# A two-layer decoder trunk on one core: the column sums of a norm's modulation, the routing's small steps and some waits are moved

**Trace summary.** The page is one execution under the profiler, slowest core; times in us unless marked ns, Lnnn a source line. Parts: engine busy times, 40 slices in busy tenths (PEclk is TensorE's granted clock), DMA queues, the critical chain, the costliest instruction groups (busy, mean ns, idle before and its releaser), DMA issues.

```text
span 1562.7 us, 22953 instructions
## 1 busy us (share of the span) xinstructions
PE 1513.3 (97%) x7335; PEld 1253.3 (80%) x7335; DVE 1335.3 (85%) x1510; ACT 1119.2 (72%) x1430; POOL 35.6 (2%) x47
## 2 busy tenths in 40 slices
PE   5989999999999988999999999999999999999997
PEld 3888788888788867888888888888888888888885
DVE  6898888787657768989989999989999999999997
ACT  2666644444456676888888888788788888888875
POOL 2000000000000001000000000000000000000100
PEclk9999999999989999999999999999999999999999
DMA  9976799999444538999999999999999999999990
GB/s 356 392 280 216 246 354 330 330 321 338 153 114 158 148 102 273 394 396 394 393 392 372 392 375 373 393 379 370 393 378 371 393 378 373 390 360 377 397 378 29
DMA packets 214308, 506.01 MB, mean 324 GB/s; under 512 B 16962, under 2 KB 17220, under 8 KB 214244
## 3 DMA queue, kind: packets, MB, share of 16 engines
q1 hardware_dynamic: 207072, 485.55, 85.5%
q0 software_dynamic: 4224, 13.75, 2.4%
q10 hardware_dynamic: 2948, 5.90, 1.0%
HBM read 498.05 MB, written 7.09 MB: 323 GB/s over the span
## 4 chain that ended last, share of the span: by engine, by line
PE 88%; DVE 6%; ACT 3%; issue 2%; DMA 1%; SPq 0%; ACTq 0%; DVEq 0%
PE PS L1624 27%; PE PS L1626 27%; PE PS L1625 27%; PE PS L1629 3%; PE PS L1956 2%; DVE w_lo L1001 2%; DMA raw<-in_ada_w 1%; ACT w_hi L560 1%; ACT area L649 1%; DVE grow L1053 1%; DVE area L1093 1%; PE PS L2061 0%; SPq L420 0%; ACT xn L610 0%; ACT area L750 0%
## 5 line engine op out<-in xcount | busy, mean ns | idle before, releaser
L1001 DVE TENSOR_TENSOR w_lo<-raw,w_hi 128x1024 fp32r<-128x1024 f32 x604 | 722.6, 1222 | 123.8 <-ACT w_hi L560 108.3
L560 ACT ACTIVATE w_hi<-raw 128x1024 fp32r<-128x1024 f32 x604 | 629.7, 1058 | 235.4 <-PE PS L1626 221.8
L1624 PE MATMUL PS<-w_hi,hT_hi 128*128 128x512 f32 x1280 | 505.2, 395 | 8.2 <-DVE area L1093 4.0
L1626 PE MATMUL PS<-w_hi,hT_lo 128*128 128x512 f32 x1280 | 499.7, 390 | 0.0
L1625 PE MATMUL PS<-w_lo,hT_hi 128*128 128x512 f32 x1280 | 499.4, 390 | 0.0
L1624 PEld LDWEIGHTS PS<-w_hi,hT_hi 128*128 128x128 f32 x1280 | 241.2, 188 | 60.7 <-DVE area L1093 4.6
L1001 DVE TENSOR_TENSOR w_lo<-area,w_hi 128x1024 fp32r<-128x1024 f32 x224 | 266.5, 1221 | 22.3 <-ACT w_hi L560 17.4
L1626 PEld LDWEIGHTS PS<-w_hi,hT_lo 128*128 128x128 f32 x1280 | 241.0, 188 | 50.8
L1625 PEld LDWEIGHTS PS<-w_lo,hT_hi 128*128 128x128 f32 x1280 | 241.3, 189 | 49.3 <-issue 0.7
L560 ACT ACTIVATE w_hi<-area 128x1024 fp32r<-128x1024 f32 x224 | 233.2, 1060 | 32.6 <-PE PS L1626 32.4
L1624 PE MATMUL PS<-w_hi,sT_hi 128*128 128x512 f32 x560 | 223.7, 399 | 2.1 <-DVE w_lo L1001 2.1
(11 more groups left out here) (236 smaller groups left out, 1027.6 us busy)
## 6 DMA issues: line engine op xcount, KB each, us to landing
raw<-in_moe_w SPq DMA_DIRECT2D x448, 512.0 KB, 6.2
area<-in_moe_w SPq DMA_DIRECT2D x224, 512.0 KB, 6.0
raw<-in_ada_w SPq DMA_DIRECT2D x96, 512.0 KB, 6.1
raw<-in_ffn_w SPq DMA_DIRECT2D x84, 512.0 KB, 5.2
raw<-in_w_in SPq DMA_DIRECT2D x56, 512.0 KB, 6.1
raw<-in_w_out SPq DMA_DIRECT2D x16, 512.0 KB, 3.7
ye_rows_dram<-area ACTq DMA_DIRECT2D x8, 512.0 KB, 6.7
grow<-in_ada_b POOLq DMA_DIRECT2D x4, 512.0 KB, 7.3
```

The costliest lines, as they stand in the source:

```text
L560: nc.scalar.activation(w_hi[:, w % SPLIT, :], src, ACT.Copy).then_inc(sem("hi_ready"), 1)
L1001: nc.vector.tensor_tensor(w_lo[:, w % SPLIT, :], src, w_hi[:, w % SPLIT, :], ALU.subtract).then_inc(sem("raw_used"), 1)
L1624: nc.tensor.matmul(dst, a_hi, b_hi, start=start, stop=False, skip_group_check=True)
L1626: return nc.tensor.matmul(dst, a_lo, b_hi, start=False, stop=stop, skip_group_check=True)
```

**Starting point.**

| | before |
|---|---|
| median of 3 runs | 1562.98 us |
| profiled execution | 1564.49 us, span 1562.7 us |
| TensorE matmuls busy | 1513.3 us (97%) |
| VectorE busy | 1335.3 us (85%) |
| ScalarE busy | 1119.2 us (72%) |
| GpSimd busy | 35.6 us (2%) |
| granted TensorE clock, mean | 0.988 |
| chain that ended last | PE 88%, DVE 6%, ACT 3%, issue 2%, DMA 1% |

**Computes.**

```python
for i in range(DEPTH):                       # DEPTH = 2, D = 1024
    mod = silu(c) @ ada_w[i] + ada_b[i]      # 1 x 6144
    sh1, sc1, g1, sh2, sc2, g2 = jnp.split(mod, 6, axis=-1)
    h = rmsnorm(x, norm_g[i, 0]) * (1.0 + sc1) + sh1
    mixed = mixer(h @ w_in[i])               # diff. attention (4 heads) | mLSTM (4 heads)
    x = x + g1 * rmsnorm(mixed @ w_out[i], norm_g[i, 1])
    h = rmsnorm(x, norm_g[i, 2]) * (1.0 + sc2) + sh2
    if i % 2 == 0:
        y = (silu(h @ ffn_w1[0]) * (h @ ffn_w3[0])) @ ffn_w2[0]          # 1024 -> 3584 -> 1024
    else:
        gates = top2_softmax(h @ router_w[0])                            # 8 experts
        y = sum(gates[:, e] * swiglu(h, moe_w1[0, e], moe_w3[0, e], moe_w2[0, e]) for e in range(8))
    x = x + g2 * rmsnorm(y, norm_g[i, 3])
```

**Change tried.**

- The columns of pieces 6 to 9 of layer 1 (shift and scale of its second norm) are no longer taken at the change of layers. GpSimd copies their sums out of the shared area (`kept_sums`), and TensorE adds them behind the last product of layer 1's mixer, ahead of the transposes.
- In the scaling of layer 1's second norm, VectorE takes every other pair of row blocks (`split_last`).
- The first normalised rows are written by ScalarE; VectorE only inverts the root, between two ada tiles. GpSimd's store and reload of the attention bias waits for the first modulation (`ada_taken` 4).
- `slot_places` goes from VectorE to GpSimd, and `router_rest` to the last expert.
- Waits: `last_down` waits for each weight quarter at its first use; `keep_busy` counts change at several places; `gate_chain` comes at s == 11; some semaphores are merged.

```diff
+        kept_sums = {6: part(12288, D), 8: grow[:, 1, :]}
...
             pool.wait_ge(sem("bias_rows_copied"), 1)
+            pool.wait_ge(sem("ada_taken"), 4)
             pool.dma_start(scratch[:, :, :].rearrange("h p n -> p h n"), brows).then_inc(sem("bias_stored"), 16)
...
             gw_load(pool, 2)
+            pool.wait_ge(sem("late_cols_summed"), 1)
+            pool.wait_ge(sem("x_added"), 4 * NT)
+            nc.gpsimd.tensor_copy(kept_sums[8], late_sum(8)).then_inc(sem("sums_moved"), 1)
             stabilisers(1)
+            pool.wait_ge(sem("late_rows_taken"), 6)
+            nc.gpsimd.tensor_copy(kept_sums[6], late_sum(6)).then_inc(sem("sums_moved"), 1)
...
+            slot_places()
             pool.wait_ge(sem("rows_stored"), 16 * NT)
-            pool.wait_ge(sem("list_zeroed"), 16)
-            pool.wait_ge(sem("places_ready"), 1)
...
+            def split_last(banks):
+                act.wait_ge(sem("late_cols_taken"), 2)
+                for b in range(4):
+                    turns[0] += 1
+                    t = turns[0]
+                    if b % 2 == 0:
+                        act.wait_ge(sem("turned"), t)
+                        act.wait_ge(sem("hT_lo_done"), t - 2)
+                        for j in range(2):
+                            k = 2 * b + j
+                            ins = nc.scalar.activation(htmp[:, 0, j * S:(j + 1) * S], PS[:, banks[b], j * S:(j + 1) * S],
+                                                       ACT.Identity, bias=modcol[:, 24 + k:25 + k], scale=modA[:, 1, k:k + 1])
+                        after(ins)
+                    else:
+                        act.wait_ge(sem("odd_rows"), b // 2 + 1)
+                    nc.scalar.activation(hT_hi[:, 2 * b:2 * b + 2, :], htmp[:, b % 2, :].rearrange("p (k n) -> p k n", k=2),
+                                         ACT.Copy).then_inc(sem("hT_hi_done"), 1)
...
+            for i in range(NT):
+                act.wait_ge(sem("x_inverted"), i + 1)
+                for half in (slice(0, NC), slice(NC, D)):
+                    nc.scalar.activation(xn[:, i, half], xs[:, i, half], ACT.Copy, scale=small[:, 4 + i:5 + i]
+                                         ).then_inc(sem("xn_ready"), 1)
...
+                dve.wait_ge(sem("late_cols_taken"), 2)
+                odd_rows(1)
+                lo_rows(0)
+                lo_rows(1)
+                dve.wait_ge(sem("hT_lo_done"), turns[0] + 2)
+                odd_rows(3)
+                lo_rows(2)
+                lo_rows(3)
...
                 for q in range(AHEAD, PASS_Q):
                     extras(ps, q)
-                    if last and q == 4:
+                    if last and q == 10:
+                        router_rest()
+                    if last and q == 12:
...
             first_rows()
-            router_rest()
-            slot_places()
...
                 def meanwhile():
-                    keep_busy(3 if l else 2)
-
+                    keep_busy(1)
+
+                pe.wait_ge(sem("x_added"), 8 * l + 2)
                 if l == 0:
-                    pe.wait_ge(sem("x_added"), 2)
                     for n in range(6, 10):
                         ins = ada_reduce(n)
                     ins.then_inc(sem("ada_summed"), 1)
+                else:
+                    pe.wait_ge(sem("sums_moved"), 2)
+                    for n in range(6, 10):
+                        ins = columns(kept_sums[n // 2 * 2][:, (n % 2) * NC:(n % 2 + 1) * NC], PS[:, 5, 4 * n:4 * n + 4])
+                    ins.then_inc(sem("late_cols_summed"), 1)
...
                 ch = NCH - 1
-                for q in range(PASS_Q - 4, PASS_Q):
-                    pe.wait_ge(sem("raw_used"), dense.raw(q))
                 pe.wait_ge(sem("sT_lo_done"), dense.chunk(ch))
...
+                            if b == 0 and n == 0:
+                                pe.wait_ge(sem("raw_used"), dense.raw(PASS_Q - 4 + qq))
...
-            late_columns((0, 1, 2, 3), 0)
+            late_columns((0, 1, 2, 3), 0).then_inc(sem("late_cols_summed"), 1)
             pe.wait_ge(sem("late_rows_taken"), 2)
-            keep_busy(1, 2)
-            turn("xn_ready", (5, 6), NEXT_TURNED,
-                 lambda: late_columns((6, 7), 1).then_inc(sem("late_cols_summed"), 1))
-            late_columns((8, 9), 7).then_inc(sem("late_cols_summed"), 1)
+            turn("xn_ready", (5, 6), NEXT_TURNED)
             pe.wait_ge(sem("late_cols_taken"), 1)
             keep_busy(1, 1)
```

More of the change, by code:

```diff
@@ L288, in trunk @@
         place = sb("place", [P, 4, 4])
+        chosen = sb("chosen", [P, 2, NT, 8])
         acol = sb("acol", [P, NT, 8])
@@ L399, in trunk, with late_sum @@
         FETCHED, RETURNED = NE, 1
+        kept_sums = {6: part(12288, D), 8: grow[:, 1, :]}
+        def late_sum(n):
+            return part(LATE_PLACE[1, n] * NC, D)
         def early_acc(n):
@@ L465, in _ @@
         def _(pool):
-            pool.dma_start(lamc[0:N_BUCKETS, 4:4 + H], rel_bias).then_inc(sem("rel_loaded"), 16)
+            pool.dma_start(lamc[0:N_BUCKETS, 4:4 + H], rel_bias).then_inc(sem("small_loaded"), 16)
             gw_load(pool, 0)
             pool.dma_start(lamrow, lam_vec.rearrange("l f d -> (l f) d").partition_broadcast(P)
-                           ).then_inc(sem("lam_loaded"), 16)
+                           ).then_inc(sem("small_loaded"), 16)
             pool.dma_start(gbias[:], gate_b.rearrange("l t h -> (t h) l"), allow_slow_non_contiguous=True
-                           ).then_inc(sem("gbias_loaded"), 16)
+                           ).then_inc(sem("small_loaded"), 16)
             def gate_row_loads(l, sub, g, n):
@@ L480, in gate_row_loads @@
                                ).then_inc(sem(f"grow_loaded{2 * l + sub}"), 16)
-            pool.dma_start(tokens, tables[:, 1536:1538]).then_inc(sem("tokens_loaded"), 16)
-            pool.wait_ge(sem("slots_zeroed"), 1)
-            pool.dma_start(slot_list[0:NE * P, :].rearrange("(p e) o -> p (e o)", p=P), slot_tab).then_inc(sem("list_zeroed"), 16)
+            pool.dma_start(tokens, tables[:, 1536:1538]).then_inc(sem("lists_set"), 16)
+            pool.wait_ge(sem("constants_set"), 2)
+            pool.dma_start(slot_list[0:NE * P, :].rearrange("(p e) o -> p (e o)", p=P), slot_tab).then_inc(sem("lists_set"), 16)
             pool.wait_ge(sem("bias_rows_copied"), 1)
+            pool.wait_ge(sem("ada_taken"), 4)
             pool.dma_start(scratch[:, :, :].rearrange("h p n -> p h n"), brows).then_inc(sem("bias_stored"), 16)
@@ L491, in _ @@
                 pool.dma_start(biasT[:, h, :], skew).then_inc(sem("bias_loaded"), 16)
-            pool.wait_ge(sem("ada_taken"), 4)
             gate_row_loads(0, 0, 0, 3)
@@ L518, in _, with slot_places, after @@
                 pool.dma_start(xn_rows[i * P:(i + 1) * P, :], xn[:, i, :]).then_inc(sem("rows_stored"), 16)
+            def slot_places():
+                rank, expert, at, inside = (place[:, i, :] for i in range(4))
+                steps = [0]
+                def after(ins):
+                    steps[0] += 1
+                    ins.then_inc(sem("pool_step"), 1)
+                    pool.wait_ge(sem("pool_step"), steps[0])
+                pool.wait_ge(sem("lists_set"), 16 * 2)
+                pool.wait_ge(sem("ranks_taken"), 1)
+                nc.gpsimd.tensor_copy(gate_tok[:, :, 1], tokens)
+                nc.gpsimd.tensor_copy(token_id, tokens)
+                for n in range(2):
+                    nc.gpsimd.tensor_copy(expert[:, 2 * n:2 * n + 2], topi[:, :, n])
+                    ins = nc.gpsimd.tensor_tensor(chosen[:, n], pick[:, n], ranks[:, :, 0:NE], ALU.mult)
+                after(ins)
+                four = chosen.rearrange("p n a b -> p (n a) b")
+                after(nc.gpsimd.tensor_tensor(four[:, :, 0:4], four[:, :, 0:4], four[:, :, 4:8], ALU.add))
+                after(nc.gpsimd.tensor_tensor(four[:, :, 0:2], four[:, :, 0:2], four[:, :, 2:4], ALU.add))
+                after(nc.gpsimd.tensor_tensor(rank, four[:, :, 0], four[:, :, 1], ALU.add))
+                nc.gpsimd.tensor_scalar(inside, rank, float(P), None, ALU.is_lt)
+                after(nc.gpsimd.tensor_scalar(at, expert, float(P), None, ALU.mult))
+                after(nc.gpsimd.tensor_tensor(at, at, rank, ALU.add))
+                nc.gpsimd.tensor_scalar(rank, inside, -float(NE * P), float(NE * P), ALU.mult, ALU.add)
+                after(nc.gpsimd.tensor_scalar(expert, expert, float(NE - 1), None, ALU.is_lt))
+                after(nc.gpsimd.tensor_tensor(inside, inside, expert, ALU.mult))
+                after(nc.gpsimd.tensor_tensor(rank, at, rank, ALU.add))
+                nc.gpsimd.tensor_copy(list_at, rank)
+                after(nc.gpsimd.tensor_scalar(at, at, float(P), None, ALU.add))
+                after(nc.gpsimd.tensor_tensor(at, at, inside, ALU.mult))
+                after(nc.gpsimd.tensor_copy(rows_at, at))
+            slot_places()
             pool.wait_ge(sem("rows_stored"), 16 * NT)
```

(80 more changed lines are left out.)

**Estimate beforehand.** The prediction took TensorE as the bound, busy for 97% of the span and 88% of the chain that ended last. Its terms, 2 + 2.8 + 0.7 + 1 + 3.5 - 1 + 1 = 10 us, gave 1553 us, range 1547.5 to 1558.

**Outcome.** Run time went down by 0.86%.

The changed kernel takes 1550.17 us (median of 4 runs, 1548.79 to 1550.85) against 1563.04 us for the kernel before in the same series (4 runs). The ratio is 0.9914 with a 95% interval of 0.99 to 0.9928: 12.9 us faster, inside the stated range of 1547.5 to 1558 us and in its faster half.

A forecast was written before the change was run, and what follows sets the result against it.

The forecast's parts named there:

- the finer waits: Dense layer's last down product: four waits taken one by one, start about 1.3 us sooner, fewer half-clock matmuls; 2 us for both.
- the moved columns: From layer 0 to layer 1: column matmuls moved behind layer 1's mixer's last product, TensorE back about 2.8 us sooner.
- Start of the experts: Router's rest and slot places off VectorE: TensorE's 2.47 us wait and the 0.63 us matmuls behind it go, 3.5 us gained.
- The loss in the last expert: Router's rest comes back in the last expert, where VectorE has little slack: 1 us lost.
- The scaling split between ScalarE and VectorE: Layer 1's scalings, 1.02 us a pair: two pairs go to VectorE, about 0.7 us net gained.
- 2 to 3 us sooner to the first product: Kernel start: two normalisations leave VectorE, bias traffic waits; full DMA in the mixer returns most as weight waits, 1 us kept.
- one filler less ahead of the dense layer: Ahead of the dense layer, one matmul without use fewer on TensorE: about 1 us gained.
- The rival: TensorE idle and at half clock at each stage, VectorE behind in the last expert: 1567 us; chance of slower 0.05.

**Why the prediction was right, and which steps were not.**

The forecast was 1553 us (1547.5 to 1558) by a sum of seven terms, 10 us together; 12.9 us was measured. The direction and the range held, and the three largest terms named the right places, but two of them were too small because of the clock; one step failed, one effect was missed, and one term can't be shown.

- **The main cause: the change of layers.** The two traces differ there by 7.8 us of 13.8: the changed kernel is 2.12 us ahead at the last chunk of the dense part and 9.96 us ahead in layer 1's mixer. TensorE waits 0.78 us in place of 2.11 us ahead of the dense layer's last down product and runs that product without a stretch at half clock, and the column sums that nobody needs yet no longer stand around the second transposes. Forecast were 2 us for the finer waits and 2.8 us for the moved columns. With the finer waits alone added to the kernel before, the time fell by 3.1 us (ratio 0.998, 0.9969 to 0.9992), 2.9 us in the trace. With the columns (and the fillers that they had replaced) put back into the changed kernel, the time rose by 4.1 us by the ratios (their intervals just overlap) and the stretch took 5.6 us more in the trace. The two parts, 8.5 us, are 0.7 us more than the 7.8 us, which is as much as the last part of this stretch scatters between kernels with the same code there (32.23 to 32.94 us).
- **Why those terms were mis-sized: the clock.** The forecast said that TensorE would start the last down product about 1.3 us sooner, and it did (1.34 us). It gave 0.7 us for the clock; it was 1.60 us for this product alone (12.61 us at a granted clock of 0.86, 11.01 us at 1.00, where 1.00 is 2.4 GHz and 0.50 is 1.2 GHz). That this is clock and not waiting was shown with two matmuls without use set into the gap of the kernel before: the start still hung on the same split, and the product took 10.96 us at 1.00. The moved columns were put at 2.8 us up to layer 1's first product; put back, they cost 4.2 us there, as each group of 16 took 3.41 us at a low clock in place of 2.3, and another 1.4 us behind it, which the forecast had not counted. Between the two traces these are 3.31 and 1.59 us: before, the matmuls of layer 1 were at half clock from 438.15 until 443.0 us (granted 0.50), afterwards only from 429.78 until 432.0 (0.52). The Trainium skill, page "TensorE: Matmul & The Clock Gate", section "What's actually happening", states that a clock gate gives TensorE half or full clock by how busy it has lately been. The traces agree: matmuls of 512 columns follow each other at 0.43 us behind the gap of 2.11 us and at 0.23 us without it.
- **Start of the experts**: 3.5 us forecast, 3.39 us measured. With the router's rest and the slot places put back on VectorE, TensorE's wait of 2.47 us and its matmuls of 0.63 us returned, 3.3 us in that stretch of the trace (the whole time rose by 1.3 us by the ratios, which is within their intervals). The loss in the last expert was forecast as 1 us; it was 0.86 us.
- **The scaling split between ScalarE and VectorE**: 0.7 us forecast, 1.52 us measured from the first scaling to the rank matmuls. It was not tried alone. In the trace the last part of the transposed rows is ready 5.5 us after the first scaling in place of 7.1.
- **Failed step: at the start, "2 to 3 us sooner to the first product", of which, as the DMA is full, "most comes back as waits for weights: 1 us kept".** Neither half came. The head start at the first product was 1.08 us, and none of it came back: it was 2.37 us at the end of layer 0's mixer (170.14 to 167.77), and 2.8 us as the mean over three traces of each kind. The waits for weights shrank: between 36 and 80 us ScalarE waited for them for 9.8 to 13.2 us in three kernels with the old start, and for 2.6 to 6.1 us in four with the late bias transfers. With the bias transfers alone moved back to their old place it waited 11.3 us, and the mixer ended at 170.83 us, as in the kernel before. So the traffic had to leave the time ahead of the last ada tiles for anything to be gained; the same bytes later, behind the tiles that everything waits for, held up nothing that showed. Whether the two normalisations taken off VectorE, or the fillers that were regrouped at the start, add to it is not shown, as neither was put back alone. A full DMA says only that some bytes are late, not that the needed ones are. For everything ahead of the last down product the forecast had 2 us (1 us kept, 1 us for a filler less) and 2.12 us was measured; that this agrees is luck.
- **Missed term: the forget gate's chain one step earlier**, which the forecast left out. With it back at its old place the stretch from the first product to the first score maximum took 38.9 us in place of 37.7, and VectorE was idle for 1.84 us behind ScalarE. How much of the 2.8 us is this and how much the bias traffic can't be split: put back alone, the chain moved the end of the mixer by 2.1 us (169.83) and the bias transfers by 3.1 us (170.83), more than 2.8 us together.
- **Not shown: "one filler less ahead of the dense layer: about 1 us".** In the pair of traces it lost 0.22 us. The matmul without use is gone, but both groups of transposes there now run at half clock, 1.95 and 1.83 us where they took 1.07 and 1.19. Over the traces, the stretch from the first new rows to the first scaling takes 10.4, 12.0 and 10.3 us with the old count and 10.7, 9.2, 9.5, 11.0 and 10.9 us with the new one: 0.7 us on average, less than the spread. It was not tried alone.

The rival was that fewer fillers and TensorE's new waits for GpSimd's copies leave it idle and at a low clock, while VectorE falls behind in the last expert. Its first and last part did come true, with 0.2 us ahead of the dense part and 0.9 us in the last expert; no wait of TensorE for GpSimd's copies shows in the trace. The gains in the other stretches outweighed it.

**What to carry to other kernels.**

A stretch between two stages that stand on one busy engine has to be read twice: once for the idle time, once for the pace of the matmuls behind it; here an idle time of 2.11 us cost another 1.6 us in pace. The totals of busy and idle time over the whole span do not show this. Small matmuls that nobody needs yet belong where the engine would run filler, not between a transpose and the scaling that waits for it. When the DMA is full, ask which tile is waited for next and move everything else behind it; here 1.9 us on the last ada tile were regained so.

**What the runs showed of the hardware that was not expected.**

- The pace of matmuls changes a little after the gap, not in it. In the kernel before, the first matmuls behind the 2.11 us gap followed each other at 0.23 us, and from 412.35 us on eight at 0.43 us (its timeline):

```profile
412.12 0.41 PE L1625 MATMUL PS<-w_lo,sT_hi 128*128 128x512 f32 x1
412.35 0.61 PE L1626 MATMUL PS<-w_hi,sT_lo 128*128 128x512 f32 x1
412.76 0.63 PE L1624 MATMUL PS<-w_hi,sT_hi 128*128 128x512 f32 x1
```

- The clock also fell without a gap ahead of it: in the changed kernel TensorE was busy from 418 to 424 us, with one-column matmuls and transposes, and the granted clock of that stretch is 0.80. In the next one, which holds a wait of 1.86 us, it is 0.50, the lower level (windows of the changed kernel, with the same columns as before: length, busy time by engine, clock, DMA share, GB/s).

```profile
418.00:424.00 6.00, 6.00 (x43) 5.88 (x42) 4.78 (x9) 4.27 (x10) 0.00 (x0) 0.80 0.31 87
424.00:430.00 6.00, 4.14 (x14) 2.54 (x13) 4.52 (x9) 5.24 (x13) 0.00 (x0) 0.50 0.38 102
```

- Most of GpSimd's small steps take 0.19 to 0.31 us, but two of them took 1.17 and 1.21 us, just while VectorE ran its 1.2 us splits with two operands from SBUF:

```profile
579.16 0.19 POOL L549 COPY place<-routing 128x2 f32<-128x2 f32 x1
...
579.66 1.17 POOL L549 COPY place<-routing 128x2 f32<-128x2 f32 x1
580.79 1.21 POOL L550 TENSOR_TENSOR chosen<-routing 128x16 f32<-128x16 f32 x1
```

```profile
579.56 1.23 DVE L1080 TENSOR_TENSOR w_lo<-raw,w_hi 128x1024 fp32r<-128x1024 f32 x1
...
580.71 1.21 DVE L1080 TENSOR_TENSOR w_lo<-raw,w_hi 128x1024 fp32r<-128x1024 f32 x1
```

  Two more took 0.58 and 0.76 us (from 583.49 and 585.43 us), while VectorE ran its 0.69 us subtractions for `hT_lo`, with two operands as well (from 583.32 and 585.41 us).

  The Trainium skill, page "GPSIMD Engine Reference", section "1. Specifications", says that GpSimd shares its SBUF interfaces with VectorE and contends with VectorE instructions that have two SBUF inputs. The trace agrees. VectorE's splits kept their 1.2 us, and GpSimd was not on the path here.
